# A cap on the weight transfers in flight over the last 32 units of a transformer block's weight stream

### What is the reference?

```python
mod = c_act @ w_ada[l] + b_ada[l]
shift1, scale1, gate1, shift2, scale2, gate2 = jnp.split(mod, N_MOD, axis=-1)
h = modulate(rms_norm(x, g_mix[l]), shift1, scale1)
proj = h @ w_in[l]
...
mix = jnp.concatenate([attn, sgu], axis=-1) @ w_out[l]
x = x + gate1[:, None, :] * mix
h2 = modulate(rms_norm(x, g_ffn[l]), shift2, scale2)
ff = jnp.square(jax.nn.relu(h2 @ w_ff1[l])) @ w_ff2[l]     # w_ff1 2048x8192, w_ff2 8192x2048
x = x + gate2[:, None, :] * ff
```

### Which lines change?

Before SyncE issues a unit of the last 32 places, it now also waits until the unit four places ahead in the stream has landed; for the last twelve places, three places ahead. The ring, the slots, the order of the stream and the work of the other engines stay as they are.

```diff
 FINE = tuple(range(2 * FFK // KU - 7, 2 * FFK // KU))
+
+
+def window(p):
+
+    return len(PLAN) if p < len(PLAN) - 32 else 4 if p < len(PLAN) - 12 else 3
...
             for p, unit in enumerate(PLAN):
                 if not BRINGS[p]:
                     continue
+                if p >= window(p):
+
+                    before = p - window(p)
+                    for hf in range(2):
+                        sp.wait_ge(raw_in[SLOT[before][hf]], 16 * loads(before, hf))
                 for hf, name in enumerate(("K0", "V0") if unit[1] == "KV" else unit[1:2]):
                     old = occupant(p, hf)
```

### What does the profiler show before the change?

How to read it: one execution, slowest core, us unless ns; L and a number is a source line. 1 busy time by engine, 2 the same in 40 slices (tenths; PEclk the granted TensorE clock), 3 DMA queues, 4 the chain that set the end, 5 groups by cost and what they waited for, 6 DMA issues and landing times.

```text
span 782.7 us, 7721 instructions; the slowest of 8 cores (775.1 to 782.7 us)
## 1 busy us (share of the span) xinstructions
PE 662.6 (85%) x2808; PEld 510.5 (65%) x2808; DVE 633.1 (81%) x667; ACT 438.6 (56%) x615; POOL 34.8 (4%) x35
## 2 busy tenths in 40 slices
PE   4329887689599899888889959999999999997878
PEld 2327665566476687665677747887777777775656
DVE  1749988877999888776998898988787778877876
ACT  5524224246722343266767768877776767765545
POOL 1000000000000000010000000111111101100000
PEclk9759999999999999998999999999999999999899
DMA  8999999999999999999999999999999999999991
GB/s 276 337 329 310 340 346 345 344 322 344 340 350 322 349 343 347 343 328 342 346 344 322 347 343 350 337 332 343 346 343 328 343 341 344 340 335 338 339 330 66
DMA packets 36219, 258.61 MB, mean 330 GB/s; under 512 B 4043, under 2 KB 4299, under 8 KB 4949
## 3 DMA queue, kind: packets, MB, share of 16 engines
q1 hardware_dynamic: 35892, 256.55, 96.5%
q10 hardware_dynamic: 290, 1.58, 0.6%
HBM read 257.59 MB, written 0.52 MB: 330 GB/s over the span
## 4 chain that ended last, share of the span: by engine, by line
DMA 41%; DVE 26%; PE 23%; ACT 7%; issue 2%; POOL 0%; SPq 0%; ACTq 0%; POOLq 0%
DMA raw<-in_stream 38%; DVE w_lo L833 12%; DVE raw L848 10%; PE bank L1165 6%; PE bank L1167 6%; PE bank L1166 6%; ACT w_hi L481 3%; DMA span<-in_span 3%; ACT sq L676 1%; ACT xhat L502 1%; PE bank L1412 1%; PE bank L1195 1%; PE bank L1196 1%; PE bank L1188 1%; PE bank L1377 1%
## 5 line engine op out<-in xcount | busy, mean ns | idle before, releaser
L833 DVE TENSOR_TENSOR w_lo<-raw,w_hi 128x1024 fp32r<-128x1024 f32 x290 | 344.0, 1228 | 89.0 <-ACT w_hi L481 86.7
L481 ACT ACTIVATE w_hi<-raw 128x1024 fp32r<-128x1024 f32 x290 | 293.2, 1052 | 168.0 <-DMA raw<-in_stream 149.8
L1165 PE MATMUL bank<-w_hi,h_hi 128*128 128x512 f32 x608 | 253.7, 417 | 86.7 <-DVE w_lo L833 75.2
L1166 PE MATMUL bank<-w_hi,h_lo 128*128 128x512 f32 x608 | 244.1, 402 | 0.0
L1167 PE MATMUL bank<-w_lo,h_hi 128*128 128x512 f32 x608 | 244.0, 401 | 0.0
L848 DVE SCALAR_TENSOR_TENSOR raw<-raw,c_row 128x2048 f32<-128x2048 f32 x88 | 199.7, 2286 | 13.2 <-DMA raw<-in_stream 13.0
L1165 PEld LDWEIGHTS bank<-w_hi,h_hi 128*128 128x128 f32 x608 | 118.3, 195 | 133.3 <-DVE w_lo L833 81.2
L1167 PEld LDWEIGHTS bank<-w_lo,h_hi 128*128 128x128 f32 x608 | 118.2, 194 | 26.7
L1166 PEld LDWEIGHTS bank<-w_hi,h_lo 128*128 128x128 f32 x608 | 118.7, 195 | 22.5
L1165 PE MATMUL bank<-w_hi,ff_hi 128*128 128x512 f32 x100 | 42.6, 426 | 10.6 <-DVE w_lo L833 10.4
L502 ACT ACTIVATE xhat<-xhat,mod,a 128x512 f32<-128x512 f32 x16 | 12.2, 808 | 65.9 <-DVE a L867 65.9
(11 more groups left out here) (162 smaller groups left out, 525.2 us busy)
## 6 DMA issues: line engine op xcount, KB each, us to landing
raw<-in_stream SPq DMA_DIRECT2D x239, 1024.0 KB, 18.5
x_tok<-in_x SPq DMA_DIRECT2D x4, 1024.0 KB, 10.3
x<-in_x_own ACTq DMA_DIRECT2D x1, 1024.0 KB, 16.1
raw<-in_stream SPq DMA_DIRECT2D x2, 512.0 KB, 16.7
ws<-in_w_s_t ACTq DMA_DIRECT2D x1, 512.0 KB, 10.4
out<-y SPq DMA_DIRECT2D x2, 256.0 KB, 9.5
vecs<-in_vecs SPq DMA_DIRECT2D x1, 65.0 KB, 20.1
wf_raw<-in_w_f SPq DMA_DIRECT2D x1, 64.0 KB
```

Source lines behind the costliest of these rows:

```text
L481: act.activation(w_hi[:, half % HALVES, :, :], raw[:, SLOT[s][hf], part:part + 2, :], ACT.Copy).then_inc(w_rounded, 1)
L833: dve.tensor_tensor(w_lo[:, SLOT[s][hf], part:part + 2, :], raw[:, SLOT[s][hf], part:part + 2, :], w_hi[:, half % HALVES, :, :].bitcast(F3 ...
L1165: pe.matmul(dst, lhsT=hi, rhs=wh, start=start, stop=False)
L1166: pe.matmul(dst, lhsT=lo, rhs=wh, start=False, stop=False)
```

### How long did it take before?

| | |
|---|---|
| time, median of 3 runs | 788.49 us (788.07 to 800.96) |
| the profiled execution | 784.66 us, span 782.7 us |
| spans of the 8 cores | 775.1 to 782.7 us |
| busy share of the span | TensorE 85%, VectorE 81%, ScalarE 56% |
| bytes moved | 258.61 MB, mean 330 GB/s |

### What happened to the run time?

About level: a run takes 0.22% less time than it did.

With the cap the kernel takes 786.59 us (median of 17 runs) where it took 788.49 us (median of 17 runs). The ratio is 0.9978, with a 95% interval of 0.9968 to 0.9988: 0.2% faster, about 1.7 us.

What follows compares the result with a forecast made beforehand. The prediction took the DMA stream to bound the kernel. A 3 us gain from laggards catching up less 1 us of bubbles gave about 2, say 2.5 us with the chance of full catch-up: 786 us, between 780 and 791.

Steps and rivals of the forecast that it cites:

- The lag of some engines: At the end of the flow, some of the 16 DMA engines lag the others by about 6 us.
- The laggards gain 3 of 6 us, and the last twelve units land earlier by as much: In the stream's tail, the cap lets lagging DMA engines catch up; the end moves by 3 us.
- a full catch-up: In the stream's tail, lagging engines draw fully level, put at 8 us; its chance lifts the expected gain to 2.5 us.
- The end behind the last landing: The last unit's matmuls start at 776.1 us, about 4.5 us after its landing, because units before it landed late.
- Bubbles where a leading engine runs dry: Over the last 98 us, capped leading DMA engines run out of work: a loss of 1%, about 1 us.
- The 4.82 us: Ahead of the first quartered unit, TensorE waits 4.82 us for landings, since a unit's matmuls take less than its transfer.
- The low clock of a waiting TensorE: While TensorE waits for landings its clock is low; named as counting against the gain, with no size of its own.
- The way to the slower side: Lag wanders between engines, waits let some run dry, flow falls 6% over 98 us: 794.5 us; over 2% slower, chance 0.03.

### Why was the prediction right, and which of its terms were off?

The forecast was 786 us, 2.5 us faster, between 780 and 791 us; measured were 786.59 us and 1.7 us (0.9 to 2.5 us by the interval). The path was right: lagging engines, a cap that lets them catch up, and idle engines as its price. Both terms of the sum, 3 us of gain and 1 us of loss, were too small, 4.3 and 2.7 us, and that their difference came out near is in part luck. Point by point:

**The main cause.** The stream is handed to 16 DMA engines that don't keep level. Without the cap, with about 6.5 units of 1 MB in flight, the last part of a late unit landed 11.2 us after its first; a unit counts only when the last part is there. The cap lets the engines ahead run out of work and the ones behind catch up: with it 2.3 us lie between the first and last part. The landings come earlier by it, but not much. The gain is idle time of the engines that is no longer there: from a landing well ahead of the cap to the last one, the engines were idle for 4.25 us (mean of the 16 and of the cores) in place of 5.85 us, 1.6 us less, of the size of the 1.7 us that the time fell by. The next 33 MB from that landing on, all but the last 7 MB of the stream, have landed after 100.7 us in place of 103.6 us. That waits which never bind (a cap of 8 on a ring of 8 slots) left the time at 0.9999 of that before, the idle time at 5.8 us and these landings at 103.4 us, shows that it is the number in flight that does it. A cap of 3 over twelve places, of 3 or 4 over 32 and of 4 over 96 all took 0.9977 to 0.9985 of the time before: with three or more in flight neither its depth nor its length made a difference that could be measured, to within some 1.5 us.

**The lag of some engines was read rightly.** The prediction took it from the end of the flow, which fell from 300 to 88 and 46 GB/s some 6 us ahead of the last landing. In steps of 2 us the engines' busy share was 0.95, 0.41, 0.20, 0.17, 0.10 and 0.02 there, and with the change 0.97 until 2 us before the stop.

**"The laggards gain 3 of 6 us, and the last twelve units land earlier by as much": the gain was more, 4.3 us, but not as landings.** In the last 7 MB the engines were idle for 5.4 us without the cap and for 1.1 us with it. The landings gained 2.9 us (103.6 - 100.7) up to the seventh unit from the end and lost most of it behind. Without the cap the leading engines had by then brought much of the last seven units: of their 7.3 MB (seven units of 1.05 MB) 4.9 were left to move, which took 19.7 us with most engines idle for a part of it. With the cap 7.0 MB were left and took 21.9 us with nearly all engines at work. So 2.2 of the 2.9 us are given back, and the last landing is 0.7 us earlier. The 6 us of draining were no 6 us to be won: to hold the leading engines back early costs traffic of theirs. The few engines left in the drain do work faster: in the five steps from 764 us the flow over the busy share gives 365 / 0.90 / 16 = 25 GB/s for one engine, where all sixteen at work had 340 / 16 = 21 GB/s. Over the whole of that stretch this evens out, 21.4 GB/s for a busy engine without the cap and 21.2 with it, so it isn't what the gain was lost to. The prediction also put a full catch-up at 8 us, more than the 6 us of lag it had read; no row gives the 8.

**The end behind the last landing** went from 9.0 to 8.3 us. The prediction had named it (the last unit's matmuls started about 4.5 us after its landing, since the units before had landed late), but had no term of its own for it. The 4.5 us were high: on that core the last half of the unit landed at 772.3 us, 3.8 us ahead of the matmuls, and the mean over the cores is 2.2 us. With the change it is 1.5 us, and that is the whole 0.7 us; the matmuls (2.9 us) and what follows them (3.9 us) took the same. Without the cap the last six landings came 2.7 us apart, as fast as TensorE works a unit off (12 x 0.23 = 2.8 us), so what was piled up stayed; with it they come 3.1 us apart, and a part is worked off. With 3 in flight over twelve or 32 places the end behind the last landing was 7.6 us, with 2 it was 6.7 us. 2.9 - 2.2 + 0.7 = 1.4 us is the change of the tail in the traces, beside the 1.7 us that the timed runs show; these shares come from one execution of each kernel with 8 cores, with a standard error of a few tenths, and the split between them is less sure than the total. The idle time saved (1.6 us) and the earlier last landing (0.7 us) agree within their errors. For the two kernels with 3 in flight all the way the tail in the traces was shorter by only 0.6 and 0.3 us, where their timed runs gained 1.7 and 1.8 us; a single execution does not show a gain of this size surely.

**Bubbles where a leading engine runs dry, 1% of 98 us or 1 us: there, but 2.7 us.** This is the term that was sized worst. The engines were idle for 3.1 us in the 33 MB ahead of the last seven units and for 0.4 us without the cap. The loss is not spread over the capped stretch: it lies in the dips where a cap sets in (the flow fell to 183 and to 149 GB/s for one slice each), and between them the engines are busy for 0.95 of the time or more (mean of the cores, in steps of 2 us), as before. So its length costs nothing (a cap of 4 held three times as long took 0.9985 of the time before) and its depth does: 4 in flight left the engines idle for 0.4 us more than without a cap, 3 for 2.1 to 2.2 us more. TensorE didn't feel the first dip (busy for 9.90 of the 10 us around it), but what wasn't moved there has to be moved later, in a stream that sets the end.

**TensorE's waits.** The 4.82 us that the prediction gave as TensorE's wait are ScalarE's idle time before the first quartered unit; TensorE's own was 2.13 us. The low clock of a waiting TensorE, named without a price, cost nothing that shows: the mean granted clock of the last 45 us was 0.94 without the cap and with it.

**The way to the slower side** was a flow down by 6% over 98 us and 794.5 us. Of the caps that were run, only 2 in flight goes there: flow down by 12% (340 to 298 GB/s), DMA engines busy for 0.88 of the time, 8 us slower; the idle time of the engines in the tail was 12.8 us in place of 5.85, 7 of these 8 us. The Trainium skill (DMA: Bandwidth & Descriptors, "Anatomy of one DMA — SWDGE (gpsimd) path") fits a transfer's time as about 2.0 us plus its bytes over 436 GB/s, so with a part that doesn't depend on the size. That two in flight leave the engines idle here agrees with there being such a part; its size was not measured, and these transfers are issued by another path than that of the fit.

**What stays open.** Whether cores gain from one another's caps, since all eight have them, wasn't tried. Nor which engines lag, and why: the increments are not told apart by engine. And the order among the five caps that gained can't be told from these runs.

### What carries over to other kernels?

In a stream that is bound by DMA, a deep queue is no head start: a unit is there when the slowest of its 16 parts is, so count landings and not bytes, and look at the time from issue to landing against the time for one unit. Cap what is in flight at the number that still covers the round trip (here three units of 1 MB, 9.2 us of traffic; with two the kernel lost 1%), and expect tenths of a per cent: of the 4.3 us of idle time that the cap saved in the drain, 2.7 came back where it set in. A drain at the end of the flow is not time to be won in full; ask what holding the leading engines back costs.

### What did the runs show of the hardware?

The first and the last of the 16 parts of one transfer, all issued at once on one queue, arrived some 11 us apart, and this grew slowly along the stream: over the last 60 transfers of the kernel before, from 9.0 us (the first ten) to 11.1 us (the last ten; means of the cores). Limiting what was in flight brought it to 5.2 us (4 in flight), 2.6 us (3) and 1.5 us (2).

A DMA engine that worked beside fifteen others had 21 GB/s, and one of the few left at the end had 25 GB/s. The two halves of the last unit went in packets of 4 KB, the other units in packets of 8 KB: in the 4 us in which both kinds were on the way and most engines busy, 12 to 8 us ahead of the last landing before, an engine moved 17 GB/s in the small packets and 22 in the large.
